# Twice the descriptor scratch for the gathers, and expert ids found one tile at a time to make room

## The chip, the cores and the metric

The kernel runs on one core of a Trainium2 chip. The metric is the device time of one execution in microseconds (us), the median of several runs. Line numbers are those of the kernel before.

## What is computed

One decoder layer for 1024 prompt tokens and 64 sample tokens: two token mixers (retention and a gated linear recurrence), and then a channel mixer that retrieves experts by product keys. The change lies in the latter, cut here to what matters:

```python
def peer(x, w_q, k1, k2, u_tab, v_tab):
    q = (xf @ w_q).reshape(T, 8, 256)
    v1, i1 = lax.top_k(s1, 16)             # s1, s2: scores of both halves of q against 128 keys
    v2, i2 = lax.top_k(s2, 16)
    sc, pidx = lax.top_k(v1[..., :, None] + v2[..., None, :], 16)
    expert = (e1 * 128 + e2)               # 8 heads x 16 experts of a token
    g = jax.nn.softmax(sc)
    act = gelu(einsum('td,tkd->tk', x, u_tab[expert]))
    out = einsum('tk,tkd->td', g * act, v_tab[expert])
```

Both tables have 16384 rows of 1024 floats. All arithmetic is float32, but for the exact splits noted below.

## The kernel before, in words

**Stages.** Up to some 480 us the first mixer half and the first group's queries are made; to 1300 us the second mixer half; to 1640 us the queries of the later groups; to 3046 us three groups of 256 tokens are summed over all experts; the rest is a tail for the last two tiles of 128 tokens. The prompt is four groups (G 0 to 3) of two tiles, the sample tokens are one tile of their own.

**Gathers.** For each token column of a tile, the 128 partitions need 128 rows of `peer_u`, one for each partition. `gather` (line 1566) issues on POOL one indirect DMA of 128 rows of 4 KB into one of `VD` = 6 row buffers. VectorE (DVE) multiplies the rows by the tokens' activations and sums (`dot`, line 1748), and so frees the buffer. A gather waits for the job that last used its buffer, so at most 6 are under way; from job `WIDE` (in the tail) on there are `VW` = 11 buffers. In the tail the gathers read `peer_v`, and DVE (`vrow`, line 1758) or TensorE (line 2387) adds the weighted rows. There are 1408 gathers. The descriptors of what POOL issues are written to a scratch at the start of SBUF, `dynamic_dma_scratch_size` bytes of each partition.

**Ids of a head.** `piece` (line 1669) cuts the top-k work of one head (a unit; 8 heads in each of 4 groups with two tiles each, and 4 units of the sample tile) into 16 pieces on DVE. The last calls `ids` (line 1646): the candidates' ids minus the wanted place, over both tiles at once (line 1649, into `hot`, 128 x 2 x 16 x 54), then the least absolute value of each row of 54 (line 1651, into `eidx`). `dl_` is a chain: the instruction adds one to a semaphore and DVE waits for it before the next. `eidx` is what the gathers read; `idx_ready` counts a head.

**Order of the work.** Each engine's order is written out by hand. `stages()` gives each stage its jobs (gathers and their dots) and its pieces; DVE's `quarter` (line 1811) does, for each of 32 steps: a one-hot times weights (line 1829, into `oh1w`, two buffers), the step's pieces, the step's two or so jobs. TensorE (PE) does for each step one block of the sum over experts (line 2349, 16 matmuls) and then, behind a wait for `oh1w`, the scatter of four tokens (line 2336). ScalarE builds the other one-hots and copies the scatter out. SP streams `peer_v` into the four slots of `vbuf`.

**Memory.** `hot` is also home to early tiles: `cT`, `lam` and a square buffer before 100 us, and `xs`, `ps` of the sample tile in the tail (`sample_sums`).

Of the kernel before, what the change touches and what calls it, by code (L numbers as in the profile page):

```python
# [23 lines left out]
ALU = mybir.AluOpType  # L24
ACT = mybir.ActivationFunctionType
AX = mybir.AxisListType.X

P = 128
D = 1024
KC = D // P  # L30
SEQ = 1024
NB, NS = 8, 8
TS = NB * NS
# [8 lines left out]
LATER = SEQ - FIRST  # L42
TA = FIRST + TS
CW = DK + DK + P
TOPK = 16
# [8 lines left out]
NCAND = 54  # L54
# [218 lines left out]
def program(nc, I, O, S):  # L273

    ctx = ExitStack()

    def sem(name):
        return ctx.enter_context(nc.semaphore(name))

    def sb(c, name, shape, dt=F32):  # L280
        return c.enter_context(nc.sbuf_tensor(name, shape, dt))

    def bc(ap, axis, shape):
        return ap.unsqueeze(axis).broadcast_to(shape)
# [18 lines left out]
    with ctx:  # L303
# [8 lines left out]
        dl_ = Chain(nc.vector, dve_chain)  # L312
# [7 lines left out]
        def carve(home, lo, shape):  # L320

            n = math.prod(shape[1:])
            ap = home[0:shape[0], lo:lo + n]
            names = "abcd"[:len(shape) - 1]
            if len(names) == 1:
                return ap
            return ap.rearrange(f"p ({' '.join(names)}) -> p {' '.join(names)}", **dict(zip(names[1:], shape[2:])))
# [3 lines left out]
        def early_tile(shape):  # L331

            lo, n = bump[0], math.prod(shape[1:])
            bump[0] += n
            assert bump[0] <= top[0]
            return carve(flat, lo, shape)
# [10 lines left out]
        vbuf = sb(ctx, "vbuf", [P, VB, D])  # L347
        htok = sb(ctx, "htok", [P, 2, D])
        eidx = sb(ctx, "eidx", [P, 2, 2, P], U32)
        gw = sb(ctx, "gw", [P, 2, 2, H, TOPK])  # L350
        scr = sb(ctx, "scr", [P, 2, 2 * PW])
        tvf = sb(ctx, "tvf", [P, 2, 2, 2, TOPK])
# [3 lines left out]
        cand, cid = ccid[:, 0, :, :], ccid[:, 1, :, :]  # L356
        bp, bpf = sb(ctx, "bp", [P, 2, TOPK], U32), sb(ctx, "bpf", [P, 2, TOPK])
        place = sb(ctx, "place", [P, 2, TOPK])
        hot = sb(ctx, "hot", [P, 2, TOPK, NCAND])
        gsum = sb(ctx, "gsum", [P, 2 * H])  # L360

        iota4 = sb(ctx, "iota4", [P, NKEY, 2], BF16)
# [11 lines left out]

        rows_, vbuf_, htok_ = (t[:, :, :].rearrange("p a b -> p (a b)") for t in (rows, vbuf, htok))
        hot_ = hot[:, :, :, :].rearrange("p t k n -> p (t k n)")
        x3_, sqb_ = (t[:, :, :].rearrange("p k t -> p (k t)") for t in (x3, sqb))
        scr_, ccid_ = scr[:, :, :].rearrange("p a b -> p (a b)"), ccid[:, :, :, :].rearrange("p w a b -> p (w a b)")
        gw_ = gw[:, :, :, :, :].rearrange("p a b h k -> p (a b h k)")  # L380
# [60 lines left out]
        bump[0] = after_wo  # L441
        ada = [early_tile([P, KC, ADA_W]) for u in range(len(EARLY) - 1)] + [ada_late]
        row = [early_tile([ROWS, ADA_W]) for u in range(2)]
        cT = carve(hot_, LATER + 72, [P, KC, 1 + NB])
        lam = [carve(hot_, LATER + 144 + 8 * i, [P, KC]) for i in range(5)]
        sq = [carve(hot_, 0, [P, LATER]), carve(x3_, 0, [P, LATER])]
        rstdA = carve(x3_, LATER, [P, TA])
        tmp0 = carve(x3_, LATER + TA, [P, KC, TS])
# [875 lines left out]
        sc0 = vbuf[:, :, :].rearrange("p s (h n) -> p (s h) n", n=2 * PW)  # L1324
        scst = [carve(sqb_, u * 2 * PW, [P, 2 * PW]) for u in range(2)]
        stg = [carve(x3_, u * D, [P, D]) for u in range(2)]
        xs, ps = (hot_[:, q * 512:(q + 1) * 512].rearrange("p (k t) -> p k t", t=TS) for q in range(2))
        ssc = vbuf[:, 0, :].rearrange("p (h n) -> p h n", n=PW)
        spare = scr[:, :, :].rearrange("p a b -> p (a b)")
        acc = {SAMPLE: htok[:, 0, :], NT - 3: htok[:, 1, :], NT - 2: htok[:, 0, :]}  # L1330
# [8 lines left out]
        tk, dk, idx_ready, max_ready, exp_ready = (sem(n) for n in ("tk", "dk", "idx_ready", "max_ready", "exp_ready"))  # L1339
# [48 lines left out]
        def picks_slot(g):  # L1388
            return 1 if g == NGRP else g % 2
# [42 lines left out]
        with nc.Block() as block:  # L1432
# [170 lines left out]
            def _(v):  # L1603
# [41 lines left out]

                def ids(G, h, nt):

                    shp = [P, nt, TOPK, NCAND]
                    dl_(v.tensor_tensor(hot[:, 0:nt, :, :], bc(cid[:, 0:nt, :], 2, shp), bc(bpf[:, 0:nt, :], 3, shp), ALU.subtract))  # L1649
                    with nc.allow_low_precision(reason="the smallest distance of each row is a whole number below 2**14"):  # L1650
                        v.tensor_reduce(eidx[:, picks_slot(G), 0:nt, h * TOPK:(h + 1) * TOPK], hot[:, 0:nt, :, :], AX, ALU.min, apply_absolute_value=True).then_inc(idx_ready, 1)

                def soft_low(G):

# [14 lines left out]
                def piece(x):  # L1669
# [45 lines left out]
                    elif p == 12:  # L1715
                        v.wait_ge(tk, at + 13)
                        for t in range(nt):
                            ins = v.match_replace(cand[:, t, :], vals[:, t, 0:8], cand[:, t, :], LOW)
                        ins.then_inc(tk, 1)
                        v.wait_ge(tk, at + 14)  # L1720
                        for t in range(nt):
                            ins = v.max(vals[:, t, 8:16], cand[:, t, :])
                        ins.then_inc(tk, 1)
                    elif p == 13:
                        v.wait_ge(tk, at + 15)
                        for t in range(nt):
                            ins = v.max_index(bp[:, t, 8:16], vals[:, t, 8:16], cand[:, t, :])
                        ins.then_inc(tk, 1)
                    elif p == 14:
                        v.wait_ge(tk, at + 16)  # L1730
                        v.tensor_scalar(bpf[:, 0:nt, :], bp[:, 0:nt, :], float(ID_STEP), None, ALU.mult).then_inc(tk, 1)
                    else:
                        v.wait_ge(tk, at + 17)
                        ids(G, h, nt)
                        if h == (NSU if G == NGRP else H) - 1:
                            soft_low(G)
# [216 lines left out]
                for row in plan[7:]:  # L1953
                    i = row[0]
                    g, q = divmod(i, 4)
# [594 lines left out]
```

## Time and profile before

| | us |
|---|---|
| median of 3 runs | 3487.52 |
| lowest, highest | 3482.64, 3498.01 |
| the profiled execution | 3484.01 |
| its span (first to last instruction) | 3482.2 |
| TensorE's granted clock over the span, share of full | 0.971 |

The span is what the views below divide. PE is TensorE's matmuls, PEld its weight loads, DVE VectorE, ACT ScalarE, POOL GpSimd, SP the queue that issues plain loads. A gather's record on POOL is the writing of its descriptors; its transfer is counted under DMA.

### The profile page before, as it was taken

The page shows a single profiled execution, that of the slowest core. Times are in us where ns is not written, and L with a number is a line of the kernel's source. Part 1 is how long each engine was busy: PE and PEld are TensorE (multiplying, and loading weights), DVE is VectorE, ACT ScalarE, POOL GpSimd, SP SyncE. Part 2 cuts the span into 40 slices and gives each one's busy share as a digit, 9 for nine tenths or more (in the row PEclk, how much of TensorE's full clock was granted, in tenths as well). Part 3 has the DMA queues.
Part 4 walks back from the last instruction along what each step waited for, and adds up shares of the span by engine and source line. Part 5 has one row for each costly group of instructions (what it writes and reads, how often), then busy time and mean ns, then how long its engine had stood idle before and what let it go on. Part 6 is the DMA issues. An engine that isn't in the chain of part 4 may idle for free.

```text
span 3482.2 us, 55691 instructions
## 1 busy us (share of the span) xinstructions
PE 3190.8 (92%) x18226; PEld 2566.9 (74%) x18226; DVE 2700.8 (78%) x5874; ACT 1384.3 (40%) x3092; POOL 1834.2 (53%) x1436
## 2 busy tenths in 40 slices
PE   7999998999999989887999999999998999998655
PEld 4777776666666658776878888888877888887655
DVE  3333356998988987889899999999998887666765
ACT  4444321333333221587555555555654565100110
POOL 0000002565577764234667766677765556666776
PEclk9999999999999999999999999999999999999888
DMA  8445354888899998889999999999999999999998
GB/s 270 150 151 151 132 178 137 273 274 284 281 324 328 334 341 293 281 284 368 360 387 388 403 387 400 397 390 399 401 361 373 385 406 382 395 410 408 396 379 309
DMA packets 429453, 1127.21 MB, mean 324 GB/s; under 512 B 42112, under 2 KB 166400, under 8 KB 429312
## 3 DMA queue, kind: packets, MB, share of 16 engines
q0 software_dynamic: 204800, 745.10, 57.3%
q1 hardware_dynamic: 219744, 370.53, 29.8%
q10 hardware_dynamic: 4768, 9.96, 0.7%
q8 instruction: 56, 0.92, 0.1%
q14 instruction: 85, 0.70, 0.1%
HBM read 1098.83 MB, written 26.62 MB: 323 GB/s over the span
## 4 chain that ended last, share of the span: by engine, by line
PE 33%; DVE 18%; DMA 14%; POOL 13%; issue 7%; ACT 2%; another core or an unknown queue 0%; ACTq 0%; SPq 0%; POOLq 0%; DVEq 0%
PE vacc L2349 16%; POOL rows L1566 11%; DMA rows<-in_peer_u,eidx 10%; DVE rows L1748 8%; PE scat L2283 5%; PE vacc L934 4%; DMA vbuf<-in_peer_v 3%; POOL W L1566 2%; PE vacc L2263 2%; DVE oh1w L1829 1%; PE vacc L905 1%; DVE hot L1649 1%; PE scat L2336 1%; DMA rows<-in_peer_v,dots 1%; PE tps L2295 1%
## 5 line engine op out<-in xcount | busy, mean ns | idle before, releaser
L1566 POOL DMA_INDIRECT rows<-in_peer_u,eidx x1080 | 1436.9, 1330 | 1436.1 <-DVE dots L1748 693.5
L2349 PE MATMUL vacc<-W,vbuf 128*128 (+1 forms) x6144 | 1424.0, 387 | 39.0 <-DMA vbuf<-in_peer_v 33.0
L1748 DVE CUSTOM_DVE_ANT_0 rows<-rows,htok 128x1024 f32<-128x1024 f32 x1080 | 1288.8, 1218 | 154.8 <-DMA rows<-in_peer_u,eidx 135.8
L2349 PEld LDWEIGHTS vacc<-W,vbuf 128*128 128x128 f32 x6144 | 1156.1, 192 | 188.9 <-issue 38.9
L2083 ACT ACTIVATE oh<-iota,e2s 128x128 bf16<-128x128 f32 x1536 | 486.5, 391 | 16.5 <-DMA scratch_sc<-sqb 7.5
L934 PE MATMUL vacc<-W 128*128 128x384 f32 x1280 | 429.5, 492 | 1.2 <-ACTq L811 1.2
L934 PEld LDWEIGHTS vacc<-W 128*128 128x128 f32 x1280 | 240.8, 191 | 168.1 <-issue 6.3
L2090 ACT ACTIVATE W<-scat 128x256 f32 (+1 forms) x320 | 122.5, 383 | 562.7 <-PE scat L2336 529.0
L2086 ACT ACTIVATE oh<-oh,ones 128x512 bf16<-128x512 bf16 x384 | 277.2, 722 | 12.5
L1829 DVE TENSOR_TENSOR oh1w<-oh,wpart 128x768 bf16<-128x768 bf16 x384 | 213.4, 556 | 66.5 <-PE scat L2336 45.3
L2283 PE MATMUL scat<-W 128*128 128x256 f32 (+1 forms) x1024 | 249.8, 400 | 5.4 <-DVE W L1635 5.4
L2283 PEld LDWEIGHTS scat<-W 128*128 128x128 f32 x1024 | 194.5, 194 | 44.2 <-issue 6.5
L2336 PEld LDWEIGHTS scat<-oh1w,oh 128*128 128x128 bf16 x3840 | 156.6, 97 | 85.5 <-issue 37.7
L1758 DVE SCALAR_TENSOR_TENSOR htok<-rows,dots,htok 128x1024 f32<-128x1024 f32 x109 | 140.0, 1284 | 78.9 <-DMA rows<-in_peer_v,eidx 69.8
L2336 PE MATMUL scat<-oh1w,oh 128*128 128x64 bf16 x3840 | 167.3, 192 | 33.4 <-DVE oh1w L1829 25.0
L1566 POOL DMA_INDIRECT rows<-in_peer_v,eidx x139 | 156.9, 1129 | 70.2 <-issue 34.2
L934 PE MATMUL vacc<-rows,W 128*128 128x320 f32 x640 | 179.8, 436 | 3.0 <-ACTq L811 3.0
L905 PE MATMUL vacc<-W 128*128 128x256 f32 x768 | 170.7, 383 | 0.0
L905 PEld LDWEIGHTS vacc<-W 128*128 128x128 f32 x768 | 147.7, 192 | 23.6 <-ACTq L872 1.1
L1566 POOL DMA_INDIRECT W<-in_peer_v,eidx x117 | 131.8, 1127 | 53.4 <-issue 28.3
L934 PEld LDWEIGHTS vacc<-rows,W 128*128 128x128 f32 x640 | 119.0, 190 | 53.9 <-ACTq L811 6.2
L1758 DVE SCALAR_TENSOR_TENSOR htok<-W,dots,htok 128x1024 f32<-128x1024 f32 x90 | 115.6, 1285 | 53.2 <-DMA W<-in_peer_v,eidx 47.8
(345 smaller groups left out, 3159.3 us busy)
## 6 DMA issues: line engine op xcount, KB each, us to landing
vbuf<-in_peer_v SPq DMA_DIRECT2D x384, 512.0 KB
W<-in_w_in SPq DMA_DIRECT2D x80, 512.0 KB, 6.8
W<-in_wq SPq DMA_DIRECT2D x64, 512.0 KB
vbuf<-in_w_ada SPq DMA_DIRECT2D x9, 2048.0 KB, 8.2
rows<-in_peer_u,eidx POOLq DMA_INDIRECT x1080
W<-in_w_in SPq DMA_DIRECT2D x16, 1024.0 KB, 6.4
W<-in_w_ada SPq DMA_DIRECT2D x3, 2048.0 KB, 16.1
W<-in_w_out SPq DMA_DIRECT2D x12, 512.0 KB, 9.6
```

Of the source, the lines that this page charges most:

```text
L905: mm = pe.matmul(dst, z.hnT[:, k, t * P:(t + 1) * P], w_qkv[:, k, :], start=(k == 0), stop=(k == KC - 1))
L934: mm = pe.matmul(pslice(z, pj if bank == "pj" else pk, s), w_part[j - 1][:, k, :], z.hnT[:, k, lo:hi], start=(k == 0), stop=(k == KC - 1))
L1566: g.indirect_dma_start(row_of[s], None, table[:, :], bass.IndirectOffsetOnAxis(ap=picked, axis=0)).then_inc(landed[s], 16)
L1748: v.tensor_tensor_reduce(row_of[s], row_of[s], htok[:, home, :], 1.0, 0.0, ALU.mult, ALU.add, dots_of(t)[:, c:c + 1]).then_inc(used, 1)
L1758: v.scalar_tensor_tensor(acc[t], row_of[s], w[:, c:c + 1], acc[t], ALU.mult, ALU.add).then_inc(used, 1)
L1829: v.tensor_tensor(oh1w[:, h, :, :, :, :], bc(oh1[:, j % EB, :, :, :], 1, shp), bc(wpart[:, u * QB + j, :, :, :], 3, shp), ALU.mult).then_i ...
L2083: ins = act.activation(oh2[:, h, n, :], iota[:, :], ACT.Abs, bias=e2s[:, bass.ds(k, 1)], scale=-1.0)
L2086: act.activation(oh2[:, h, :, :], oh2[:, h, :, :], ACT.Relu, bias=ones[:, 0:1], scale=-1.0).then_inc(oh2_ready, 1)
L2090: act.activation(W[:, half * HK:(half + 1) * HK, bass.ds(i * (VB * SB) + (u * P + q * SB), SB)], banks[q % 2][:, 0:SB * HK].rearrange("p ( ...
L2283: mm = pe.matmul(scat[u][:, 0:n], wq[j % 4][:, k, :], hn2T[g][:, k, 0:n], start=(k == 0), stop=(k == KC - 1))
L2336: mm = pe.matmul(banks[h][:, n * HK:(n + 1) * HK], oh2[:, h, n, :], oh1w[:, h, j, n // 2, :, n % 2], start=(j == 0), stop=(j == 2), skip_g ...
L2349: mm = pe.matmul(vacc[:, k, :], vbuf[:, s, k * P:(k + 1) * P], W[:, e1, :].rearrange("p o t -> p (o t)"), start=(clear and s == 0 and k % ...
```

## The change

The scratch is 4096 bytes a partition in place of 2048. To make room, `hot` holds one tile (128 x 16 x 54, 3456 bytes a partition less), and `ids` does the subtraction and the reduction for each tile in turn. The early tiles `cT` and `lam` and the late `ps` find other homes.

```diff
-        hot = sb(ctx, "hot", [P, 2, TOPK, NCAND])
+        hot = sb(ctx, "hot", [P, TOPK, NCAND])
...
-        cT = carve(hot_, LATER + 72, [P, KC, 1 + NB])
-        lam = [carve(hot_, LATER + 144 + 8 * i, [P, KC]) for i in range(5)]
+        cT = carve(tvf_, 0, [P, KC, 1 + NB])
+        lam = [carve(scr_, 832 + 8 * i, [P, KC]) for i in range(5)]
...
-        xs, ps = (hot_[:, q * 512:(q + 1) * 512].rearrange("p (k t) -> p k t", t=TS) for q in range(2))
+        xs, ps = (home.rearrange("p (k t) -> p k t", t=TS) for home in (hot_[:, 0:512], vbuf[:, 0, 0:512]))
...
                 def ids(G, h, nt):
 
-                    shp = [P, nt, TOPK, NCAND]
-                    dl_(v.tensor_tensor(hot[:, 0:nt, :, :], bc(cid[:, 0:nt, :], 2, shp), bc(bpf[:, 0:nt, :], 3, shp), ALU.subtract))
-                    with nc.allow_low_precision(reason="the smallest distance of each row is a whole number below 2**14"):
-                        v.tensor_reduce(eidx[:, picks_slot(G), 0:nt, h * TOPK:(h + 1) * TOPK], hot[:, 0:nt, :, :], AX, ALU.min, apply_absolute_value=True).then_inc(idx_ready, 1)
+                    shp = [P, TOPK, NCAND]
+                    for t in range(nt):
+                        dl_(v.tensor_tensor(hot[:, :, :], bc(cid[:, t, :], 1, shp), bc(bpf[:, t, :], 2, shp), ALU.subtract))
+                        with nc.allow_low_precision(reason="the smallest distance of each row is a whole number below 2**14"):
+                            ins = v.tensor_reduce(eidx[:, picks_slot(G), t, h * TOPK:(h + 1) * TOPK], hot[:, :, :], AX, ALU.min, apply_absolute_value=True)
+                        if t < nt - 1:
+                            dl_(ins)
+                        else:
+                            ins.then_inc(idx_ready, 1)
...
-    nc = bacc.Bacc("TRN2", target_bir_lowering=False, num_devices=1, dynamic_dma_scratch_size=2048)
+    nc = bacc.Bacc("TRN2", target_bir_lowering=False, num_devices=1, dynamic_dma_scratch_size=4096)
```

## Rows read from the trace of the kernel before

**Rows 1.** The page: busy time of each engine, and the chain by engine

```profile
PE 3190.8 (92%) x18226; PEld 2566.9 (74%) x18226; DVE 2700.8 (78%) x5874; ACT 1384.3 (40%) x3092; POOL 1834.2 (53%) x1436
...
PE 33%; DVE 18%; DMA 14%; POOL 13%; issue 7%; ACT 2%; another core or an unknown queue 0%; ACTq 0%; SPq 0%; POOLq 0%; DVEq 0%
```

**Rows 2.** Windows view, busy time of each engine in five stretches

```profile
core 0: us, PE busy (x) PEld busy (x) DVE busy (x) ACT busy (x) POOL busy (x), PEclk, DMA share, GB/s
560.00:1300.00 740.00, 721.23 (x2727) 488.90 (x2727) 646.43 (x1239) 216.06 (x261) 463.19 (x342) 0.98 0.86 291
1380.00:1640.00 260.00, 222.45 (x1737) 195.12 (x1735) 227.63 (x689) 179.70 (x474) 90.63 (x88) 0.98 0.85 297
1740.00:2520.00 780.00, 755.57 (x5376) 652.79 (x5376) 727.66 (x1771) 445.10 (x1162) 545.80 (x397) 1.00 1.01 395
...
3300.00:3463.00 163.00, 97.61 (x626) 89.37 (x627) 103.95 (x95) 15.42 (x39) 122.00 (x114) 0.86 0.99 373
```

**Rows 3.** Chain of waits by line, 1740 to 2520 us

```profile
by line: DMA rows<-in_peer_u,eidx 34.6%; POOL rows L1566 24.1%; DVE rows L1748 14.2%; issue 13.0%; DVE oh1w L1829 3.3%; DVE hot L1649 3.1%; DVE oh L1824 2.0%; DVE eidx L1651 0.8%; DVE ti L1699 0.6%; POOL scr L1573 0.5%; DVE tvf L1691 0.4%; 
```

**Rows 4.** Chain of waits by line, 2520 to 2720 us

```profile
by line: PE vacc L2349 61.7%; DMA vbuf<-in_peer_v 17.1%; PE scat L2336 6.1%; DVE rows L1748 3.2%; issue 2.2%; DVE hot L1649 1.9%; DVE x L1858 1.4%; DVE oh1w L1829 1.0%; DVE eidx L1651 1.0%; DVE rs L1856 0.9%; ACT L2074 0.6%; DVE x L1850 0.4
```

**Rows 5.** Waits of PE, 1740 to 2520 us: in total, times, longest

```profile
PE scat L2336 <- DVE oh1w L1829: 15.5, 12, 3.4
```

**Rows 6.** Waits of DVE, 1740 to 2520 us: in total, times, longest

```profile
DVE rows L1748 <- DMA rows<-in_peer_u,eidx: 45.1, 76, 1.8
```

**Rows 7.** Gather line L1566, 1740 to 2520 us, and what ended idle time

```profile
L1566 POOL DMA_INDIRECT rows<-in_peer_u,eidx x385: 932/1352/2567, 1740.8 to 2518.2; - x193
...
  DVE dots L1748: 147.8, 99
  issue: 87.1, 286
```

**Rows 8.** Gather line L1566, 3300 to 3482 us, and what ended idle time

```profile
L1566 POOL DMA_INDIRECT rows<-in_peer_v,eidx x61: 933/1010/1987, 3304.2 to 3462.7; - x61
L1566 POOL DMA_INDIRECT W<-in_peer_v,eidx x53: 933/950/1947, 3299.7 to 3461.4; - x53
...
  issue: 33.5, 110
```

**Rows 9.** Timeline at one head: start us, duration us, engine and line

```profile
1948.74 1.95 DVE L1649 TENSOR_TENSOR hot<-ccid,bpf 128x1728 f32<-128x1728 f32 x1
1948.94 2.56 POOL L1566 DMA_INDIRECT rows<-in_peer_u,eidx  x1 [0.98 <-DVE dots L1748]
...
1950.72 1.95 DVE L1651 TENSOR_REDUCE eidx<-hot 128x32 uint32<-128x1728 f32 x1
...
1952.60 1.22 DVE L1748 CUSTOM_DVE_ANT_0 rows<-rows,htok 128x1024 f32<-128x1024 f32 x1
...
1953.74 1.22 DVE L1748 CUSTOM_DVE_ANT_0 rows<-rows,htok 128x1024 f32<-128x1024 f32 x1
1954.09 1.68 POOL L1566 DMA_INDIRECT rows<-in_peer_u,eidx  x1 [2.59 <-DVE dots L1748]
```

**Rows 10.** Timeline of POOL from the first gather

```profile
496.74 1.07 POOL L1566 DMA_INDIRECT rows<-in_peer_u,eidx  x1 [496.28 <-DVE eidx L1651]
...
499.37 0.93 POOL L1566 DMA_INDIRECT rows<-in_peer_u,eidx  x1 [0.30 <-issue]
```

**Rows 11.** Instructions on the tile hot, by line (min/median/max ns)

```profile
L1649 DVE TENSOR_TENSOR hot<-ccid,bpf x36: 1057/1951/1981, 492.5 to 2710.3; 128x1728 f32<-128x1728 f32 x32, 128x864 f32<-128x864 f32 x4
L1651 DVE TENSOR_REDUCE eidx<-hot x36: 1052/1953/1953, 494.5 to 2712.3; 128x32 uint32<-128x1728 f32 x32, 128x16 uint32<-128x864 f32 x4
```

**Rows 12.** Timeline of DVE at a sample head

```profile
787.62 1.06 DVE L1649 TENSOR_TENSOR hot<-ccid,bpf 128x864 f32<-128x864 f32 x1
788.72 1.05 DVE L1651 TENSOR_REDUCE eidx<-hot 128x16 uint32<-128x864 f32 x1
789.69 1.21 DVE L1748 CUSTOM_DVE_ANT_0 rows<-rows,htok 128x1024 f32<-128x1024 f32 x1
```

More of the change, by code:

```diff
@@ L376, in program @@
         rows_, vbuf_, htok_ = (t[:, :, :].rearrange("p a b -> p (a b)") for t in (rows, vbuf, htok))
-        hot_ = hot[:, :, :, :].rearrange("p t k n -> p (t k n)")
+        hot_ = hot[:, :, :].rearrange("p k n -> p (k n)")
+        tvf_ = tvf[:, :, :, :, :].rearrange("p u w t k -> p (u w t k)")
         x3_, sqb_ = (t[:, :, :].rearrange("p k t -> p (k t)") for t in (x3, sqb))
```

## The prediction

> **What bounds the kernel now.** I began with the page: PE is busy 92% of the span, DVE 78%, POOL 53%, and the chain that ended last is spread over PE, DVE, DMA and POOL, with POOL at 13% [rows 1]. No engine holds the kernel alone, so I read the windows by stage [rows 2]. From 560 to 1300 us PE is busy 721 of 740 us. In the three-group stage, 1740 to 2520 us, PE has 756 of 780 us, DVE 728, and the DMA engines are counted full at 395 GB/s: three things within 7% of one another. From 3300 us POOL does 114 gathers in 163 us and is idle for nothing but the 0.30 us that lies between any two gathers [rows 2, 8].
>
> Next, the chain of waits of the middle stage. Its largest entries are the gathers' landing, POOL's gathers and DVE's dots, and among the rest stands the subtraction of `ids`, line 1649, with 3.1% [rows 3]. That is 24 of 780 us, or all 13 heads of the stage at 1.95 us each. So a head's ids lie on the path there. The reader should see how: DVE frees no row buffer for some 4 us, POOL stands idle for 2.59 us of them, and then catches up gather by gather [rows 9].
>
> Last, what a gather waits for, because the first half of the change is about nothing else. A gather takes 932 ns at the least and 1352 in the middle [rows 7]. The excess has one visible cause. The gather of 1948.94 us ran under a subtraction that ended at 1950.69 (1948.74 + 1.95) and itself ended at 1951.50, which is 0.81 us later; that of 1954.09 ran under a dot that ended at 1954.96 and ended at 1955.77, again 0.81 later [rows 9]. I compared every one of the 1408 gathers of the trace with "0.935 us, or 0.81 us after the DVE instruction that it met at its start, whichever is later": one of them lasts over 0.1 us longer than that. The idle time before gathers is put down to a dot that had yet to free the buffer (147.8 us in the middle stage) and to the 0.30 us of issue (87.1 us over 286 gathers) [rows 7]. A gather that waited for room in the scratch would show as a long record with no DVE instruction behind it, or as longer issue time. There are none.
>
> **The change part by part.** *The larger scratch.* How many gathers are under way is set by the buffers: 6, and 11 in the tail. The stretch with 11 is where room could run short, and there the records are short, 950 and 1010 ns in the middle, with issue time still at 0.30 us (33.5 us over 110) [rows 8]. The very first gathers, with nothing written before them, take 0.93 to 1.07 us and are 0.30 us apart as well [rows 10]. So I price more room at nothing. Below and above: a gain of nothing, since no record waits for room, and a loss of nothing, since a gather costs the same at the first use of the scratch as late in it. 
>
> *The ids.* Of 36 heads, 32 have two tiles [rows 11]. Before, such a head has one subtraction of 1728 elements, 1.957 us, and one reduction of 1.953 us. After, it has two of each with 864 elements, and the four sample heads show what these take: 1.058 and 1.053 us [rows 11, 12]. Between a subtraction and the reduction that waits for it lie 0.03 to 0.04 us [rows 9, 12]; before there is one such gap, after there are three. So a head grows from 1.957 + 0.035 + 1.953 = 3.945 us to 2 x 1.058 + 2 x 1.053 + 3 x 0.035 = 4.327 us, by **0.38 us**. All 32 heads are 12.2 us of DVE time. The sample heads are unchanged.
>
> What of it is on the path: the eight heads of group 0 lie before 1300 us. The first gather waits for the ids of the first [rows 10] and would begin 0.38 us later, but DVE does the next three heads before it asks for its row; the later ones of the eight lie beside PE, busy 97% of its stage [rows 2]. I count nothing; if that cover were gone it is 3 us. The eight heads from 1380 to 1740 us: PE 86% and DVE 88% busy, neither full [rows 2]; I count half, 4 heads. The middle stage: all 13 by the chain [rows 3]. PE's own waits for `oh1w` bear this out, 12 of them, 15.5 us together [rows 5]: behind a head DVE is late with `oh1w`, PE's lead of two buffers runs out, and 0.38 us more lateness is 0.38 us more wait. The last three, 2520 to 2720: the chain has 1.9% of 200 us, two subtractions [rows 4]. That makes 19 heads, 7.2 us. I take **6 us**, since PE waits 12 times for 13 heads, and the longest of these, 3.4 us, shows that not each is the ids' alone.
>
> *What is queued behind.* The waits are DVE's own, so behind them stands only DVE's step: its two dots, and so the buffers, POOL's next gathers and then the rows' landing. `idx_ready` comes 0.38 us later; only the first gather waits for it closely. SP, ACT and POOL get no instruction more.
>
> *Shorter subtractions and the gathers.* A gather that meets the subtraction is held until that ends; with halves it is held 1.06 us at most in place of 1.95. That is up to 0.9 us a head, 12 us over the middle stage if all of it counted. I price it at nothing: after such a gather POOL stands idle for 2.59 us anyway [rows 9], and its row is the sixth in line, with five dots of 1.22 us and their steps before it. DVE's waits for landings, 45.1 us over 76 [rows 6], are the most that could be won in the stage; they come in the catch-up, for later gathers.
>
> *The moved homes* add no instruction. `cT` and `lam` are used at the very start, `ps` once in the tail, when the stream through `vbuf` is over. Nothing.
>
> **The sum.** The profiled execution took 3484.0 us against a median of 3487.5, in runs from 3482.6 to 3498.0. It would take 3484 + 6 = 3490; the median 3487.5 + 6 = 3493.5, and I say 3493. The unknowns leave -12 (freed gathers all count, DVE's growth hidden) to +12.2.
>
> **The rivals.** A measurement can tell about 0.5%, 17.4 us, from no change.
>
> *The scratch was short after all.* Then gathers wait in a way that the trace folds into what I put down to DVE. For it: the excess over 0.93 us is large, and POOL is 13% of the chain, 453 us or some 340 gathers at 1.35 us [rows 1, 7], with 0.4 us of excess each, 136 us. Were a quarter of it room, 34 us would go: 3487.5 + 6 - 34 = 3460. Against it: the 0.81 us rule, and the short records with 11 buffers [rows 8, 9]. 4%.
>
> *The freed gathers count.* By the lock alone 12 us in the middle stage, less my 6: 3481. Against it stands POOL's idle time behind each. The Trainium skill (SBUF — State Buffer, Who interferes with whom) has the rule: a DVE instruction with two SBUF inputs contends with a GpSimd one that reads SBUF, for the whole instruction, and `tensor_reduce` never does. By that rule, the trace agrees, with 2.56 us for the gather behind the subtraction and no delay from the reduction after it. This gives 3481, 8%, within 0.5%.
>
> *Slower: a larger scratch costs each gather.* Place: POOL's record or the 0.30 us between two. Some 340 gathers are on the chain, so x us each are 340x; with my 6 us it passes 17.4 us from x = 0.034 us on, and at 0.1 us gives 3487.5 + 6 + 34 = 3527. Against it: first and late gathers cost the same, so nothing grows with what is held [rows 7, 10]. 7%.
>
> *It does nothing:* the setting leaves the gathers as they are, and PE hides DVE's growth, being 97% busy where most heads lie. 3487. I give it 28%, for PE and DVE are near one another and the chain names only the later. My own case has 53%.
>
> **How the numbers follow.** Forecast 3493. My case, the freed gathers and nothing at all span 3475 to 3500; their unknown costs and the scatter of a median of few runs (the three shown spread over 15 us) add some 5 us above. The range is 3477 to 3505, which leaves out the first and third rivals and a little of each side. Within 0.5% (3470 to 3505): 53 + 8 + 28 less 3 that scatter carries out, 86%. Faster by more: 4 + 1 = 5%. Slower by more: 7 + 2 = 9%.
>
> **What would show it.** In the profile after: lines of `ids` with 68 subtractions and 68 reductions near 1.06 and 1.05 us; gathers at 932 ns least, 0.30 us apart, as before; DVE busy some 12 us more; a gather behind a subtraction at most 1.9 us long; PE's waits for `oh1w` in the middle stage longer by 3 to 5 us in total. I am wrong if the gathers' shortest record or gap moves, if rows land sooner after their issue, if the tail of 3300 to 3463 us changes its length, or if DVE's instructions of unchanged shape change their time because their tiles lie elsewhere.

## The result

| | before | after |
|---|---|---|
| median, us | 3487.76 | 3494.50 |
| lowest, us | 3477.28 | 3482.82 |
| runs | 22 | 22 |
| the profiled execution, us | 3484.01 | 3496.68 |
| ratio to before, 95% interval | | 1.002 (1.0012 to 1.0028) |

The kernel is 0.2% slower, 7 us, which is within 0.5% of no change. The interval excludes 1.000. Two executions before (3585.91 and 3604.10 us) and one after (3592.09 us) belong to a second, slower state and are left out of the ratio.

**The two executions.** The page of the kernel after: busy time of each engine, and the chain by engine.

```profile
PE 3194.6 (91%) x18226; PEld 2570.3 (74%) x18226; DVE 2712.8 (78%) x5938; ACT 1384.4 (40%) x3092; POOL 1820.8 (52%) x1436
...
PE 22%; DMA 15%; DVE 11%; POOL 10%; issue 5%; ACT 1%; another core or an unknown queue 0%; ACTq 0%; POOLq 0%; DVEq 0%; SPq 0%
```

DVE has 12.0 us and 64 instructions more than in [rows 1]. The chain names only 64% of the span here and named 87% there, so its shares are not compared. Why it names less is not known.

The instructions of `ids` on the tile `hot` (min/median/max ns, first and last start):

```profile
L1651 DVE TENSOR_TENSOR hot<-ccid,bpf x68: 1045/1057/1085, 492.5 to 2717.1; 128x864 f32<-128x864 f32 x68
L1653 DVE TENSOR_REDUCE eidx<-hot x68: 1052/1053/1055, 493.6 to 2718.2; 128x16 uint32<-128x864 f32 x68
```

There are 68 of each, at 1.057 and 1.053 us, where [rows 11] had 36. The last subtraction starts 6.8 us later than there (2717.1 against 2710.3).

A head in the timeline (start us, duration us, engine, line; in brackets the idle time before it and what ended it):

```profile
1950.79 1.01 POOL L1567 DMA_INDIRECT rows<-in_peer_u,eidx  x1 [0.99 <-DVE dots L1754]
1950.91 1.05 DVE L1651 TENSOR_TENSOR hot<-ccid,bpf 128x864 f32<-128x864 f32 x1
...
1951.99 1.05 DVE L1653 TENSOR_REDUCE eidx<-hot 128x16 uint32<-128x864 f32 x1
...
1953.08 1.06 DVE L1651 TENSOR_TENSOR hot<-ccid,bpf 128x864 f32<-128x864 f32 x1
...
1954.17 1.05 DVE L1653 TENSOR_REDUCE eidx<-hot 128x16 uint32<-128x864 f32 x1
1955.14 1.22 DVE L1754 CUSTOM_DVE_ANT_0 rows<-rows,htok 128x1024 f32<-128x1024 f32 x1
...
1956.64 1.67 POOL L1567 DMA_INDIRECT rows<-in_peer_u,eidx  x1 [4.84 <-DVE dots L1754]
```

The head reaches from 1950.91 to 1955.22 (1954.17 + 1.05), 4.31 us; before it reached from 1948.74 to 1952.67, 3.93 us [rows 9]. Between its instructions lie 0.03 to 0.04 us. The gather at the head before took 2.56 us under the subtraction; the one here takes 1.01. That is not the half-length subtraction's doing: it began 0.12 us ahead of the subtraction, where the other began 0.20 us behind it. But it shows what a short gather brings: POOL then sits idle for 4.84 us, where it had 2.59. The 1.55 us that the gather gave back went into the wait for the next freed buffer, and more on top.

The windows view (columns as in [rows 2]):

```profile
560.00:1300.00 740.00, 719.72 (x2721) 487.04 (x2720) 648.66 (x1246) 215.78 (x260) 464.48 (x342) 0.98 0.85 291
1380.00:1640.00 260.00, 221.97 (x1730) 195.13 (x1729) 227.80 (x700) 177.91 (x469) 89.14 (x87) 0.98 0.85 296
1740.00:2520.00 780.00, 752.46 (x5326) 650.22 (x5325) 725.69 (x1786) 441.87 (x1152) 532.32 (x396) 0.99 1.00 392
...
3300.00:3463.00 163.00, 96.01 (x630) 87.35 (x630) 102.09 (x93) 15.76 (x41) 119.79 (x111) 0.88 0.98 370
```

PE was busy 1.5 us less from 560 to 1300 us than in [rows 2], and 3.1 us less in the middle stage (752.46 against 755.57): in the same 780 us the kernel got that much less far.

PE's waits in the middle stage (in total, times, longest), and below them DVE's for landings:

```profile
PE scat L2342 <- DVE oh1w L1835: 19.3, 10, 4.5
```

```profile
DVE rows L1754 <- DMA rows<-in_peer_u,eidx: 45.5, 77, 2.1
```

PE's waits for `oh1w` grew by 3.8 us against [rows 5]. DVE's for landings stand still against [rows 6] (45.5 us against 45.1), so nothing was won there.

The chain by line from 1740 to 2520 us, and from 2520 to 2720:

```profile
by line: DMA rows<-in_peer_u,eidx 28.6%; PE vacc L2355 22.0%; POOL rows L1567 15.8%; DVE rows L1754 11.1%; issue 7.9%; DVE oh1w L1835 2.5%; DVE hot L1651 2.4%; PE scat L2342 2.3%; DVE oh L1830 1.4%; DVE eidx L1653 1.4%; DVE ccid L1644 0.5%;
```

```profile
by line: PE vacc L2355 65.4%; DMA vbuf<-in_peer_v 17.3%; PE scat L2342 6.4%; DVE rows L1754 2.3%; DVE x L1864 1.5%; issue 1.2%; DVE hot L1651 1.0%; DVE rs L1862 0.9%; DVE oh1w L1835 0.8%; ACT L2080 0.6%; DVE eidx L1653 0.6%; DVE wpart L1806
```

`hot` and `eidx` hold 3.8% of the middle stage, 29.6 us, where they held 3.9% in [rows 3]. PE's `vacc` has 22% where it had no share worth a line: the chain runs over PE for a part of the stage, though what the stage holds hardly changed. From 2520 us on `hot` and `eidx` have 1.6% where they had 2.9% [rows 4]. The share of a line in the chain is thus good for finding a candidate, not for a difference of this size.

The gather line in the middle stage, and in the tail from 3300 us:

```profile
L1567 POOL DMA_INDIRECT rows<-in_peer_u,eidx x384: 934/1326/1984, 1739.4 to 2516.9; - x192
...
  DVE dots L1754: 161.1, 107
  issue: 84.7, 277
```

```profile
L1567 POOL DMA_INDIRECT rows<-in_peer_v,eidx x66: 934/977/1977, 3299.7 to 3475.4; - x66
L1567 POOL DMA_INDIRECT W<-in_peer_v,eidx x55: 937/964/1725, 3307.8 to 3473.9; - x55
...
  issue: 34.4, 113
  remote: 11.3, 6
```

The shortest record is 934 ns against 932, and 84.7 us over 277 is 0.306 us of issue a gather (one of them 0.65), 87.1 over 286 was 0.305 [rows 7]. In the tail the medians are 977 ns (was 1010) and 964 (was 950) [rows 8], so they don't move together, and 34.4 us over 113 is again 0.30. The line "remote" is idle time that the profile can't put down to an engine of this core: 11.3 us over 6, before 7.8 over 4. More room changed no record and no gap.

**What a single execution can tell.** The last gather starts 12.7 us later than before (3475.4 against 3462.7), while the medians differ by 6.7. The same ids with the old scratch (first experiment) have the last subtraction at 2714.1 and the last gather at 3464.5, in a profiled execution 8 us below a median that is almost the change's. So the excess is best taken as scatter. The profiled executions of the kernels below lie up to 11 us from their medians (3475.6 against 3486.2), so below some 11 us I read stages for where a wait sits, and the medians for what it costs.

Part of this scatter lies behind the last subtraction on `hot`: from its start to the end of the span it is 771.9 us before, and 764.4 to 777.8 in the change and the kernels below with 1024 bytes or more. It is the same for kernels with the homes of `cT`, `lam` and `ps` as before (765.4 to 777.2) and with the moved ones (764.4 to 777.8), and the first head starts at 492.5 us before and after. No kernel moves these homes alone, but no cost of them can be seen. From the first subtraction to the last the scatter is less: 2217.8 us before and 2217.7 with 1024 bytes; 2224.6 with the change, 2221.4 with its ids alone. So what the change costs lies in the stages in which heads are made.

### The profile page after: what moved, and what is told of

Same layout as the page of the kernel before. It is cut to its first block, busy times and chain, and to the rows that moved or that the text cites. A ratio compares the mean times of both kernels' runs of the same rounds, so it can differ in the third digit from the quotient of the medians.

```text
span 3494.9 us, 55755 instructions
## 1 busy us (share of the span) xinstructions
PE 3194.6 (91%) x18226; PEld 2570.3 (74%) x18226; DVE 2712.8 (78%) x5938; ACT 1384.4 (40%) x3092; POOL 1820.8 (52%) x1436
## 4 chain that ended last, share of the span: by engine, by line
PE 22%; DMA 15%; DVE 11%; POOL 10%; issue 5%; ACT 1%; another core or an unknown queue 0%; ACTq 0%; POOLq 0%; DVEq 0%; SPq 0%
PE vacc L2355 15%; DMA rows<-in_peer_u,eidx 8%; POOL rows L1567 7%; DMA W<-in_peer_v,eidx 4%; DVE rows L1754 4%; POOL W L1567 2%; PE scat L2289 2%; PE vacc L2269 2%; PE scat L2342 2%; DMA vbuf<-in_peer_v 1%; DVE oh1w L1835 1%; DVE hot L1651 1%; DVE htok L1764 1%; DVE oh L1830 1%; DVE eidx L1653 1%
## 5 line engine op out<-in xcount | busy, mean ns | idle before, releaser
L2089 ACT ACTIVATE oh<-iota,e2s 128x128 bf16<-128x128 f32 x1536 | 486.5, 390 | 16.3 <-DMA scratch_sc<-sqb 7.2
L1567 POOL DMA_INDIRECT W<-in_peer_v,eidx x117 | 124.4, 1063 | 67.2 <-DVE htok L1764 31.4
## 6 DMA issues: line engine op xcount, KB each, us to landing
W<-in_w_ada SPq DMA_DIRECT2D x3, 2048.0 KB, 19.3
```

The source lines that it names most:

```text
L1567: g.indirect_dma_start(row_of[s], None, table[:, :], bass.IndirectOffsetOnAxis(ap=picked, axis=0)).then_inc(landed[s], 16)
L2089: ins = act.activation(oh2[:, h, n, :], iota[:, :], ACT.Abs, bias=e2s[:, bass.ds(k, 1)], scale=-1.0)
```

## The experiments

All are compared with the kernel before. "Growth" is the DVE time that an edit adds to a two-tile head, of which there are 32.

### The ids alone, the scratch as before

```diff
-    nc = bacc.Bacc("TRN2", ..., dynamic_dma_scratch_size=4096)
+    nc = bacc.Bacc("TRN2", ..., dynamic_dma_scratch_size=2048)
```

> The changed kernel with its scratch back at 2048 bytes; the ids tile by tile stay. Theory A (the growth is DVE's 0.38 us a head, the scratch does nothing): the ratio to the kernel before is that of the change, 1.002, some 6 to 7 us slower, and the gathers look the same in both. Rival B (the larger scratch costs each gather, or the shift of the tiles' homes does): the ratio falls back towards 1.000. Rival C (the larger scratch gained something and the ids cost more than was seen): it is above 1.003.

3493.09 us, ratio 1.0023 (1.001 to 1.0037). PE waits for `oh1w` 19.7 us, 13 times, at most 4.5. The whole of the slowdown is there without the larger scratch. The moved homes are in this kernel too.

### A scratch of 1024 bytes, otherwise the kernel before

> The kernel before with 1024 bytes of scratch and nothing else. Theory A (room in the scratch is never what a gather waits for, up to the 6 gathers of the main stages): unchanged to 3050 us; in the tail, where up to 11 buffers may be filled, half the room may begin to show as gathers whose record runs on with no DVE instruction behind it, and then the tail is longer. If even this shows nothing, the scratch is larger than needed by far. Rival B (2048 was already short): halving it again costs far more than 17 us, in all stages, and the shortest gather or the share of long ones grows from 560 us on.

3488.51 us, ratio 1.0009 (0.9999 to 1.002). The time hardly moved, but this is where one can learn what a full scratch looks like. The gather line from 3046 to 3300 us, where 11 buffers are in use; first of this kernel, then of the kernel before:

```profile
L1566 POOL DMA_INDIRECT rows<-in_peer_v,eidx x78: 933/1418/2008, 3053.7 to 3299.8; - x78
L1566 POOL DMA_INDIRECT W<-in_peer_v,eidx x62: 933/1408/1992, 3049.4 to 3289.9; - x62
...
  issue: 56.3, 139
```

```profile
L1566 POOL DMA_INDIRECT rows<-in_peer_v,eidx x78: 932/1012/2022, 3054.2 to 3295.6; - x78
L1566 POOL DMA_INDIRECT W<-in_peer_v,eidx x65: 932/957/1982, 3051.8 to 3299.7; - x65
...
  DVE htok L1758: 50.2, 44
  issue: 30.5, 99
```

Before, POOL waited 50.2 us for DVE to free buffers, and its issue time was 0.30 to 0.31 us but for one gap of 0.67. With 1024 bytes it no longer waits for DVE (two waits for PE, 3.4 us, are left): what ends its idle time is "issue", 56.3 us over 139, with gaps up to 0.98 us. Counted from the landings in the trace, a gather of this stretch met at most 10 earlier ones still under way before, and at most 6 here, which 92 of them did. So room does run out at 1024 bytes, in the stretch with 11 buffers: 41 of the kernel's 46 issue gaps over 0.35 us lie there. The wait takes the place of the one for DVE. It shows as issue time over 0.30 us; the longest record is as before (2008 ns against 2022). The medians did rise (1418 and 1408 ns against 1012 and 957); but none of these gathers lasts over 0.1 us longer than the prediction's 0.81 us rule gives, so it is DVE's instructions that hold them, not room.

### A scratch of 640 bytes, otherwise the kernel before

> The kernel before with 640 bytes of scratch. With 1024 bytes the deepest queue of gathers in the tail fell from 10 to 7 and the idle time called issue rose from 0.30 to 0.4 to 1.0 us. If the room goes by bytes, 640 bytes hold 4 gathers: the main stages, which have 4 or 5 under way, must now show the same longer issue time, and the tail holds 4. Theory A (room shows as issue time, and 2048 is beyond need): clearly slower than before, by 20 us and more. Rival (the setting rounds up, or the tail's 7 had another cause): unchanged.

3584.77 us in four executions, ratio 1.0277 (1.0254 to 1.03). A gather meets at most 3 earlier ones under way in the whole kernel; in the main stages it had met up to 5. (The expectation above puts "from 10 to 7" for the kernel with 1024 bytes; counted in one way it is from 10 to 6 earlier ones, or from 11 to 7 with the gather itself.) The gather line from 1740 to 2520 us, and POOL's timeline:

```profile
L1566 POOL DMA_INDIRECT rows<-in_peer_u,eidx x369: 932/1398/2104, 1740.5 to 2518.3; - x185
...
  issue: 173.6, 301
  DVE dots L1748: 83.8, 68
```

```profile
2002.03 0.95 POOL L1566 DMA_INDIRECT rows<-in_peer_u,eidx  x1 [0.70 <-issue]
2004.06 1.56 POOL L1566 DMA_INDIRECT rows<-in_peer_u,eidx  x1 [1.09 <-DVE dots L1748]
2007.69 1.56 POOL L1566 DMA_INDIRECT rows<-in_peer_u,eidx  x1 [2.06 <-issue]
2009.99 1.56 POOL L1566 DMA_INDIRECT rows<-in_peer_u,eidx  x1 [0.74 <-issue]
2011.86 0.98 POOL L1566 DMA_INDIRECT rows<-in_peer_u,eidx  x1 [0.30 <-issue]
```

Issue time went from 87.1 to 173.6 us and the wait for DVE's dots from 147.8 to 83.8 [rows 7]. The gap of 2.06 us before the gather of 2007.69 is one that no gather of this stage has in the kernel before, where the longest is 0.31; the longest here is 3.1. DVE's wait for landings rose from 45.1 us [rows 6] to 76.9, PE's for `oh1w` from 15.5 [rows 5] to 38.9. This is the signature that the rival of a short scratch would have needed at 2048 bytes. With it known, its absence there settles that rival.

How much of the 2.8% is the room's own price is not shown. The first gather into one of the added buffers starts 52 us later than before (3078.7 against 3026.9); the other half of the 104 us lies behind it, where there are 11. There the granted clock is lower as well: 0.75 from 3300 to 3463 us, where it was 0.86 [rows 2]. All four executions have a mean clock of 0.953 to 0.958, those of the kernel before in the same series 0.966 to 0.973.

### More DVE time in the burst: 0.37 us

An unused reduction of 184 elements before the subtraction; the ids are as before.

```diff
+                    if nt == 2:
+                        dl_(v.tensor_reduce(junk[:, :], ccid_[:, 0:184], AX, ALU.max))
```

> The kernel before with one more reduction over 184 elements and a wait ahead of each two-tile head's ids: its result is used by nobody, it reads one tile and costs DVE 0.38 us a head, the same as the change, while the subtraction keeps its 1.96 us. Theory A (DVE time alone): the same 6 to 7 us as the change, ratio 1.002. Rival D (the change costs more, and gathers freed earlier by the shorter subtractions give part back): this one is slower than the change, up to 12 us, ratio 1.003.

3486.91 us, ratio 1.001 (0.9999 to 1.0021). PE waits for `oh1w` 21.1 us, 13 times, at most 3.6. This is half of the change's effect. The intervals overlap, so it neither confirms the size nor denies it; PE's waits grew as in the change. I needed a larger dose.

### The ids in quarters: 1.14 us, twice as many instructions again

```diff
+                    parts = 2 if nt == 2 else 1
+                    K = TOPK // parts
...
+                        for q in range(parts):
+                            ks = slice(q * K, (q + 1) * K)
+                            dl_(v.tensor_tensor(hot[:, ks, :], ..., ALU.subtract))
```

> The ids of a two-tile head in four parts (each tile's 16 places in two halves of 8), scratch 2048: 8 instructions a head. From the fixed part of the instructions seen in the change (1.957 us against 2 x 1.058) a part of 432 elements should take 0.61 us, and a head 8 x 0.61 + 7 x 0.035 = 5.1 us, 1.15 us more than before, three times the growth of the change. Theory A: if 19 heads of 32 carry it to the end, 22 us, ratio 1.006; if it grows by more than in proportion, heads that were covered come onto the path (32 x 1.15 = 37 us, 1.0105 at the most). Rival B (the change's 6.7 us had another cause than DVE's time): under 1.004.

3508.46 us, ratio 1.007 (1.0055 to 1.0085). Its instructions on `hot`:

```profile
L1655 DVE TENSOR_TENSOR hot<-ccid,bpf x132: 596/607/1059, 494.1 to 2735.2; 128x432 f32<-128x432 f32 x128, 128x864 f32<-128x864 f32 x4
L1657 DVE TENSOR_REDUCE eidx<-hot x132: 602/603/1053, 494.8 to 2735.8; 128x8 uint32<-128x432 f32 x128, 128x16 uint32<-128x864 f32 x4
```

A head is eight instructions of 0.60 to 0.61 us with seven gaps, 5.08 us where it was 3.94. PE waits for `oh1w` 24.6 us, 13 times.

### The same dose in one instruction

An unused reduction of 920 elements, no subtraction cut.

```diff
+                    if nt == 2:
+                        dl_(v.tensor_reduce(junk[:, :], hot_[:, 0:920], AX, ALU.max))
```

> The kernel before with one unused reduction of 920 elements and a wait ahead of each two-tile head's ids, some 1.15 us of DVE, as much as the growth of the ids in four parts, but with the locks of the subtraction as before. Theory A (DVE's time in the burst is the price): as the ids in four parts, ratio 1.007. Rival F (the number of instructions with two inputs, or of waits, is a price of its own): clearly below that, 1.003 or less.

3510.34 us, ratio 1.0073 (1.0059 to 1.0087). Its instructions on `hot`:

```profile
L1652 DVE TENSOR_TENSOR hot<-ccid,bpf x36: 1058/1957/1959, 492.3 to 2740.8; 128x1728 f32<-128x1728 f32 x32, 128x864 f32<-128x864 f32 x4
L1654 DVE TENSOR_REDUCE eidx<-hot x36: 1052/1953/1955, 494.3 to 2742.8; 128x32 uint32<-128x1728 f32 x32, 128x16 uint32<-128x864 f32 x4
L1650 DVE TENSOR_REDUCE junk<-hot x32: 1097/1104/1112, 491.2 to 2739.7; 128x1 f32<-128x920 f32 x32
```

Growth is 1.104 us and a gap, as large as with quarters. The two kernels differ in all else: eight chained instructions against three, and subtractions that hold a gather for 0.61 us against 1.96. Their ratios are equal, 1.007 and 1.0073. So the price is DVE time in the burst, and neither a price of the number of instructions and chained waits nor a gain from gathers freed earlier can be seen. The two intervals of 0.0015 bound what they come to together at some 7 us; that a price and a gain of the same size cancel is not excluded, but nothing points to it.

### Two subtractions, then two reductions

One wait in place of three; `hot` is as large as before.

```diff
+                    for t in range(nt):
+                        ins = v.tensor_tensor(hot[:, t, :, :], bc(cid[:, t, :], 1, shp), bc(bpf[:, t, :], 2, shp), ALU.subtract)
+                    dl_(ins)
```

> The kernel before with the ids as two subtractions back to back and then two reductions back to back, one wait between them: four instructions a head as in the change, but two waits fewer. From the change's durations and the overlap of 0.08 us of instructions that do not wait: 2 x 1.058 + 2 x 1.053 - 2 x 0.08 + 0.035 = 4.10 us, 0.15 us more than before. Theory A: 0.15 / 0.38 of the change's 6.7 us, 2.7 us, ratio 1.0008. Rival F (what costs is the larger number of instructions or locks, not DVE's time): 1.002 as the change.

3487.02 us, ratio 0.9998 (0.9986 to 1.001). A pair of subtractions takes 2.02 us and a pair of reductions 2.01, so a head takes 4.06 us and grows by 0.13 us only: instructions that don't wait for one another overlap a little. PE waits 17.2 us, 14 times. No cost that can be told, in line with so small a dose.

### The second tile's pair one step later

The ids of the change, the scratch of before; in the step of the head only the first tile is done, the second in the next step. In this kernel and the next two it concerns the 19 heads that lie in the scatter's steps, all 13 of the middle stage among them; the other 13 stay as they were.

```diff
+                        if defer and nt == 2:
+                            ids(G, h, nt, (0,))
+                            late.append((G, h))
...
+                        if late:
+                            ids(*late.pop(), 2, (1,))
```

> The ids tile by tile, scratch 2048, but in the steps of the scatter the second tile's pair is moved to the next step, behind that step's oh1w and its two jobs of the step before. Same instructions and same DVE time as the change; only the burst of 4.3 us without a dot becomes two of 2.1 us. Theory A as I hold it (the head's cost is the burst: the buffers stay taken and PE outruns its lead of two oh1w): PE's 12 waits in the middle stage mostly go, and the kernel is at or below the one before, ratio 0.995 to 1.000. Rival E (only the sum of DVE's time counts): as the change, 1.002.

3486.2 us, ratio 1.0002 (0.9989 to 1.0015). DVE does the same instructions as in the change (2712.1 us), and no cost can be told any more. PE's waits for `oh1w` are 15.8 us, 19 times, at most 2.1: about the sum of before, in more and shorter waits. I had expected most of the sum to go. It didn't.

### The kernel before, its subtraction and reduction in two steps

> The kernel before, with the subtraction over both tiles in one step and its reduction in the next: no instruction more than before, bursts of 2 us. Theory A: faster than before by about what PE waits for oh1w behind heads, 10 to 15 us, ratio 0.996 to 0.997. Rival E: 1.000.

3478.55 us, ratio 0.998 (0.9968 to 0.9993), less of a gain than I had expected. PE's waits are 16.3 us, 20 times, at most 1.9. With nothing else than the place of one instruction changed, the kernel is faster by about what the change lost. PE's waits for `oh1w` did not fall (15.5 us before), so they aren't where this gain came from. DVE's waits for landings fell a little, from 45.1 to 42.2 us.

### The four instructions in four steps

```diff
-                            ids(G, h, nt, (0,))
-                            late.append((G, h))
+                            ids(G, h, nt, [(0, 0)])
+                            late.extend((G, h, p) for p in ((0, 1), (1, 0), (1, 1)))
```

> The ids tile by tile, scratch 2048, in the scatter's steps each of the four instructions in a step of its own: bursts of 1.06 us. Theory A: PE's waits for oh1w in the middle stage fall below the 15.8 us of two bursts, and the ratio is at or below that of the subtraction and the reduction in two steps, 0.998. If the remaining waits are not the ids' own (the other pieces fill the steps as much), it stays near 1.000, as with two bursts and the same DVE time.

3467.24 us, ratio **0.9947 (0.9934 to 0.996)**, with the ids of the change and the scratch of before: faster than both kernels. Its subtractions on `hot`, and its DVE in the timeline at a head:

```profile
L1652 DVE TENSOR_TENSOR hot<-ccid,bpf x68: 1044/1054/1085, 492.7 to 2691.6; 128x864 f32<-128x864 f32 x68
```

```profile
1944.58 1.05 DVE L1652 TENSOR_TENSOR hot<-ccid,bpf 128x864 f32<-128x864 f32 x1
...
1946.20 1.20 DVE L1762 CUSTOM_DVE_ANT_0 rows<-rows,htok 128x1024 f32<-128x1024 f32 x1
...
1947.34 1.22 DVE L1762 CUSTOM_DVE_ANT_0 rows<-rows,htok 128x1024 f32<-128x1024 f32 x1
...
1948.48 0.55 DVE L1843 TENSOR_TENSOR oh1w<-oh,wpart 128x768 bf16<-128x768 bf16 x1
1948.95 1.04 DVE L1655 TENSOR_REDUCE eidx<-hot 128x16 uint32<-128x864 f32 x1
```

A subtraction of 1.05 us, then two dots, a new `oh1w`, and only then the reduction: DVE frees buffers all along. The windows view, PE's waits and DVE's, 1740 to 2520 us:

```profile
1740.00:2520.00 780.00, 762.16 (x5429) 657.55 (x5428) 738.67 (x1820) 448.88 (x1171) 540.08 (x402) 1.00 1.01 399
```

```profile
PE scat L2353 <- DVE oh1w L1843: 7.2, 11, 1.7
```

```profile
DVE rows L1762 <- DMA rows<-in_peer_u,eidx: 32.6, 52, 1.5
```

PE does 6.6 us more work in the 780 us than before (762.16 against 755.57), waits for `oh1w` 7.2 us where it waited 15.5 [rows 5], and DVE waits for landings 32.6 us where it waited 45.1 [rows 6]. The last subtraction starts at 2691.6, 18.7 us before that of [rows 11], as much as the ratio gives (0.0053 x 3482 = 18.5 us). The whole span is 17.6 us shorter (3464.6 against 3482.2), so what the kernel gained it gained before the tail.

### The spread ids with 4096 bytes, and the change with 5376

> The version with the second tile's ids in the next step, with 4096 bytes of scratch in place of 2048. The scratch does nothing: the same ratio as with 2048, 1.000. If a larger scratch had a price or a gain that the change hid, it shows here as a difference over 0.001.

3481.91 us, ratio 0.9995 (0.9984 to 1.0007), against 1.0002 with 2048: no effect of the scratch.

> The changed kernel with 5376 bytes of scratch. The scratch does nothing: as the change, 1.002. A price for each gather that grows with the scratch would add again what 2048 to 4096 added, a gain would take it away.

3486.39 us, ratio 1.0000 (0.9986 to 1.0013), where the change itself has 1.002 (1.0012 to 1.0028). I had not expected this. PE's waits for `oh1w` are 20.7 us, 13 times, at most 4.3, as in the change, and from the first subtraction to the last its profiled execution has 2227.0 us (2224.6 with the change), so no wait that I know of went away. The intervals just touch. Whether a still larger scratch gives 0.002 back or whether builds of one kernel scatter that much stays open.

## Why the prediction was right

**The scratch, priced at nothing: right.** The ids alone give 1.0023, the whole change 1.002; spread, 2048 and 4096 give 1.0002 and 0.9995. The argument was partly incomplete: I wrote that a wait for room would be a long record or longer issue time. It is the second only, and the 1024-byte kernel shows that it can stand in place of the wait for DVE at almost no cost. "There are none" was not exact either: the trace before has 8 issue gaps of 0.60 to 2.21 us among 976, 7.0 us together. At most 9 earlier gathers were under way at any of them and at 7 of them at most 5, while 10 are seen elsewhere, so room was not their cause; the longest is a gather that also waits for a head's ids. And from 3300 us on POOL was idle for more than the 0.30 us between gathers: 7.8 us in 4 waits of the kind "remote".
**The growth of a head, 0.38 us: right.** 4.31 less 3.93 is 0.38 us, and all heads together take 146.9 us from first to last instruction where they took 134.7: 12.2 us, as summed. The page's busy time leaves out the gaps between instructions, 2.2 of the 12.2 us, so DVE's 12.0 us there (10.5 with the same ids in the first experiment) agrees in part by luck; "busy some 12 us more" should have been some 10.

**What lies on the path, 6 us: right in sign and place.** The ratio makes 0.002 x 3488 = 7.0 us (4.2 to 9.8), 0.57 of DVE's growth where I took 0.49. The change alone can't tell 6 from 7.2, and part of the close hit is luck: the four kernels with 0.37 or 0.38 us in one burst have 1.0000, 1.001, 1.002 and 1.0023, in the mean 1.0013 or 4.6 us. The larger doses give 0.0070 x 3485.5 = 24.4 us of 36.5 (32 x 1.14), and 0.0073 x 3482 = 25.4 us of 36.8 (32 x 1.15): two thirds. That speaks for the 19 heads of 32 (0.59) rather than my 0.49, if the price is in proportion to the dose, which these runs don't show. "All 13 by the chain" was read from the subtraction's 3.1% alone: the reduction of the same heads has 0.8% [rows 3], 6 us of 25, so the chain bore out only a part of a head there. PE's longer waits for `oh1w`, forecast at 3 to 5 us in the middle stage, measured 3.8, but they are only a part of the mechanism: at the threefold dose they grew by 9.1 and 14.3 us in the stage, where 13 heads had grown by some 15, for ratios that are equal.

| kernel | growth of a head, us | PE's waits for `oh1w`, 1740 to 2520: us, times, longest | ratio |
|---|---|---|---|
| before | 0 | 15.5, 12, 3.4 | 1 |
| two pairs | 0.13 | 17.2, 14, 3.7 | 0.9998 |
| unused reduction, 184 | 0.37 | 21.1, 13, 3.6 | 1.001 |
| the change | 0.38 | 19.3, 10, 4.5 | 1.002 |
| quarters | 1.14 | 24.6, 13, 4.4 | 1.007 |
| unused reduction, 920 | 1.15 | 29.8, 16, 5.0 | 1.0073 |
| spread over two steps (19 heads) | 0.38 | 15.8, 19, 2.1 | 1.0002 |
| before, in two steps (19 heads) | 0 | 16.3, 20, 1.9 | 0.998 |
| spread over four steps (19 heads) | 0.38 | 7.2, 11, 1.7 | 0.9947 |

**Freed gathers, priced at nothing: right, and nothing speaks against the reason given.** They did become shorter: the gathers that began while a subtraction of `ids` ran took 2.10 us in the mean before (17 of them) and 1.24 after (8). The 0.81 us rule held in the kernel after as well, for all of its 1408 gathers but the first. But behind a short gather POOL was idle for 4.84 us at the head shown, where it had 2.59, and quarters and the long reduction cost the same.

**The rivals.** The short scratch and the dearer gather fall by the 2048 and 4096 pairs and by records that didn't move. "It does nothing", at 28%, is the one that the change alone doesn't kill firmly, with the 5376-byte kernel at 1.0000. The larger doses do: DVE's growth isn't hidden.

**Of what would have made me wrong,** one seemed to happen in the trace: the tail's last gather came 12.7 us later. The sister kernel with the same ids has it at 3464.5, so it was that execution. I should have written the bound that a single profile allows.

**What I did not see** is that the same rows held a gain. A head with 4 us in which DVE frees no buffer [rows 9] was read as a place where 0.38 us more would hurt. It was also one whose 3.9 us could be taken apart, for 18 us.

## What to carry to other kernels

A burst on an engine that feeds two others has a price that its busy time doesn't show. My reading is that what matters is the longest time without a `dot` or an `oh1w`, against the lead that buffers give (two `oh1w`, six rows). Spreading 19 heads over four steps paid 18 us here, though DVE was busy 8.9 us more (2709.7 against 2700.8). Before buying memory for a resource, look for its own signature (here issue time over 0.30 us), and make it short on purpose once to know what that looks like. And where an expected effect is a third of a per cent, give a dose three times as large to learn the slope.

## What the runs showed of the hardware

- A gather that finds the scratch full doesn't get a longer record: its start is put off, as "issue" of up to 3.1 us in the middle stage in place of 0.30 (640 bytes, DVE and PE late behind it, ratio 1.0277).
- Room for seven gathers where eleven buffers were there cost 0.1% at most by the median, with an interval that touches no cost. Room for four had cost 52 us by the end of the stages with six buffers; of the other half, a lower granted clock may have a part.
- A gather is delayed by a subtraction (`tensor_tensor`) on DVE and not by a reduction (`tensor_reduce`). In the kernel before in two steps, the 15 that began under a subtraction of `ids` ended 0.81 us after it; the 10 that began under a reduction of 1.95 us took 0.93 to 0.94 us and ended before it.
- Two independent subtractions of 864 elements take 2.02 us as a pair, chained to others they take 1.057 us each with 0.03 to 0.04 us behind each. A chained wait costs more than its gap: three waits against one is 0.25 us a head (4.31 against 4.06), two gaps are 0.07, and the overlap that is lost is the rest.
- The ratios of whole kernels differ by 0.001 to 0.002 with no wait of `oh1w` that differs to match (4096 against 5376 bytes, the short unused reduction against the change), which is as much as the change's own effect.
